# Another order of the same instructions in the gated linear attention of a two-layer decoder step

## What was changed

It moves calls in the lists of TensorE, ScalarE, VectorE, GpSimd and SyncE: ahead of the first pair, in the loop over pairs, and right behind it. No call is added, dropped or altered. The diff gives the lists of TensorE (first three hunks), ScalarE (next two) and VectorE, with the common indentation taken off; the lists of GpSimd and SyncE are cut.

```diff
@@ -828,34 +828,34 @@
     out_tile(6, S, lambda k: ogTS[:, k, :], lambda k: slotk(GO + k // 4)[:, k % 4, :], 8, PB())
+vg_unit(0, "V", 1, [6])
 vg_unit(0, "V", 0, [7])
-vg_unit(0, "V", 1, [6])
 r_unit(0, [3])
 vg_unit(1, "V", 0, [2])
 gate_unit(0)
-norm_t(5, 13, [6])
 vg_unit(1, "V", 1)
 vg_unit(2, "V", 1)
 cum_unit(0)
 gate_unit(1)
 vg_unit(2, "V", 0)
+norm_t(5, 13, [6])
+vg_unit(3, "V", 0)
+qk_unit(0, "q", 1)
+cum_unit(1)
+vg_unit(0, "G", 0)
+qk_unit(0, "q", 0)
 norm_t(5, 14, [6])
-vg_unit(3, "V", 0)
-cum_unit(1)
-qk_unit(0, "q", 1)
 qk_unit(0, "k", 1)
-qk_unit(0, "q", 0)
+qk_unit(0, "k", 0)
+vg_unit(3, "V", 1)
 norm_t(5, 15, [7])
-qk_unit(0, "k", 0)
-vg_unit(0, "G", 0)
-vg_unit(3, "V", 1)
 s_proj(0)
 kh_t(0)
 s_proj(1)
+s_proj(2)
 vg_unit(0, "G", 1)
-s_proj(2)
+vg_unit(1, "G", 0)
 vg_unit(1, "G", 1)
-vg_unit(1, "G", 0)
 s_proj(3)
 for p in range(NPAIR):
@@ -863,21 +863,21 @@
     first, more, early = p == 0, p + 1 < NPAIR, p + 2 < NPAIR
     js = SJ.get(p, ())
     at_unit(a)
+    if not more: filler()
     if more: vg_unit(n0, "G", 0)
+    ob_unit(a)
     if not more: filler()
-    ob_unit(a)
     sb_unit(a)
     if early: vg_unit(a + 4, "V", 0)
     at_unit(b_)
-    if not more: filler()
+    if len(js) > 0: s_kv(js[0])
     if more: r_unit(p + 1)
-    if len(js) > 0: s_kv(js[0])
     if not first: wo_unit(a - 1)
     if not first: norm_t(6, a - 2, PB())
     if more: gate_unit(n1)
+    if not more: filler()
     if early: vg_unit(a + 4, "V", 1)
     if more: gate_unit(n0)
-    if not more: filler()
     ob_unit(b_)
     sb_unit(b_)
     if len(js) > 0: s_o(js[0])
@@ -885,33 +885,33 @@
     if early: vg_unit(a + 5, "V", 0)
     if more: cum_unit(n0)
     if not more: filler()
-    if not more: s_og()
     if early: vg_unit(a + 5, "V", 1)
     if len(js) > 1: s_kv(js[1])
+    if not more: s_og()
+    if more: cum_unit(n1)
     wo_unit(a)
+    if more: qk_unit(p + 1, "q", 1)
+    if more: qk_unit(p + 1, "q", 0)
+    if len(js) > 1: s_o(js[1])
+    if more: qk_unit(p + 1, "k", 0)
     if not more: filler()
-    if more: cum_unit(n1)
-    if more: qk_unit(p + 1, "q", 0)
-    if more: qk_unit(p + 1, "q", 1)
-    if len(js) > 1: s_o(js[1])
     if not first: norm_t(6, a - 1, PB())
-    if more: qk_unit(p + 1, "k", 0)
     if more: qk_unit(p + 1, "k", 1)
     if len(js) > 2: s_kv(js[2])
+    if not more: s_wo()
+    if more: vg_unit(n0, "G", 1)
+    if more: vg_unit(n1, "G", 0)
+    if len(js) > 2: s_o(js[2])
+    if more: vg_unit(n1, "G", 1)
     og_t(b_)
-    if more: vg_unit(n0, "G", 1)
-    if len(js) > 2: s_o(js[2])
-    if more: vg_unit(n1, "G", 0)
-    if more: vg_unit(n1, "G", 1)
     if more: kh_t(p + 1)
-    if not more: s_wo()
 filler(1)
 s_chain(6, 0, PB())
 wo_unit(15)
 filler(1)
+s_chain(6, 1, PB())
 norm_t(6, 14, PB())
-s_chain(6, 1, PB())
 filler(1)
 s_chain(6, 2, PB())
 filler(len(fill) - 1)
@@ -1164,18 +1164,18 @@
 sq_in(5, 13, xof(5, 13))
 sq_in(5, 14, xof(5, 14))
 hbc(5, 13, xof(5, 13), free_hb(5, 13))
+exp_g(0)
+v_copy(1)
 sq_in(5, 15, xof(5, 15))
+ln_g(0)
 v_copy(0)
-v_copy(1)
-exp_g(0)
-ln_g(0)
+exp_E(0)
 hbc(5, 14, xof(5, 14), free_hb(5, 14))
-exp_E(0)
 v_copy(2)
+hbc(5, 15, xof(5, 15), free_hb(5, 15))
 exp_g(1)
 ln_g(1)
 v_copy(3)
-hbc(5, 15, xof(5, 15), free_hb(5, 15))
 exp_E(1)
 g_silu(0, 0)
 k_copy(0)
@@ -1192,44 +1192,44 @@
     if not more: filler()
     if more: g_silu(n0, 0)
     head_sq(a)
+    if not more: filler()
     if early: v_copy(a + 4)
+    s_bf(a)
     if not first: hbc(6, a - 2, xof(6, a - 2), free_hb(6, a - 2))
-    if not more: filler()
-    s_bf(a)
     if not first: sq_out(6, a - 1)
     if more: exp_g(n1)
+    if more: exp_g(n0)
     if more: ln_g(n1)
-    if more: exp_g(n0)
     if not more: filler()
     if more: ln_g(n0)
     head_sq(b_)
+    if early: v_copy(a + 5)
     if more: exp_E(n0)
+    if not first: sq_in(6, a - 1, xof(6, a - 1))
+    if more: exp_E(n1)
     if not more: filler()
-    if early: v_copy(a + 5)
-    if not first: sq_in(6, a - 1, xof(6, a - 1))
+    sq_out(6, a)
     if not first: hbc(6, a - 1, xof(6, a - 1), free_hb(6, a - 1))
-    sq_out(6, a)
     if not more: filler()
-    if more: exp_E(n1)
+    if not more: sq_out(6, S)
+    if more: g_silu(n0, 1)
     sq_in(6, a, xof(6, a))
-    if more: g_silu(n0, 1)
     if more: g_silu(n1, 0)
+    if more: g_silu(n1, 1)
+    s_bf(b_)
     if p == NPAIR - 2: s_head()
-    s_bf(b_)
-    if more: g_silu(n1, 1)
-    if not more: sq_out(6, S)
     if more: k_copy(p + 1)
 filler(1)
+sq_out(6, 15)
+hbc(6, 14, xof(6, 14), free_hb(6, 14))
 sq_in(6, S, Xq[:, :])
-hbc(6, 14, xof(6, 14), free_hb(6, 14))
-sq_out(6, 15)
 filler(1)
 filler(1)
 hbc(6, S, Xq[:, :], free_hb(6, S))
 sq_in(6, 15, xof(6, 15))
+hbc(6, 15, xof(6, 15), free_hb(6, 15))
 filler(len(fill))
-hbc(6, 15, xof(6, 15), free_hb(6, 15))
 for f, c in f_order()[12:]:
     silu_f(1, f, c)
 for t in ROWS[:-1]:
@@ -1630,86 +1630,86 @@
 ev(5, 12)
 out1(5, 13)
 out1(5, 14)
+out2(5, 14)
 out2(5, 13)
-out2(5, 14)
+out1(5, 15)
 in1(5, 13)
-out1(5, 15)
 out2(5, 15)
 r_copy(0)
+v_copy(1)
+in1(5, 15)
+v_copy(2)
+in1(5, 14)
 v_copy(0)
-in1(5, 15)
-in1(5, 14)
 ev(5, 13)
-v_copy(1)
-v_copy(2)
 q_ev(0, 1)
+q_ev(0, 0)
 k_ev(0, 1)
-ev(5, 15)
-q_ev(0, 0)
 k_ev(0, 0)
 v_copy(3)
+ev(5, 14)
 s_r()
 s_k()
-ev(5, 14)
 s_v()
+ev(5, 15)
 s_qm()
 s_zero()
 for p in range(NPAIR):
     a, b_, n0, n1 = 2 * p, 2 * p + 1, 2 * p + 2, 2 * p + 3
     first, more, early = p == 0, p + 1 < NPAIR, p + 2 < NPAIR
     js = SJ.get(p, ())
-    if not first: in1(6, a - 2)
     at_mask(a)
     if not more: filler()
     s_upd(a)
+    if not first: in1(6, a - 2)
+    if not more: filler()
+    at_mask(b_)
     head1(a)
-    at_mask(b_)
-    if not more: filler()
     if more: r_copy(p + 1)
+    if len(js) > 0: ss_upd(js[0])
     head2(a)
-    if len(js) > 0: ss_upd(js[0])
     if not first: ev(6, a - 2)
     if not first: out1(6, a - 1)
-    if not first: out2(6, a - 1)
     if early: v_copy(a + 4)
     if not more: filler()
     s_upd(b_)
+    if not first: out2(6, a - 1)
     if len(js) > 0: so_add(js[0])
     og_ev(a)
     head1(b_)
     if not first: in1(6, a - 1)
-    if not more: s_ogev()
     if len(js) > 1: ss_upd(js[1])
     if early: v_copy(a + 5)
+    head2(b_)
+    if not more: s_ogev()
     if not more: filler()
-    head2(b_)
     out1(6, a)
+    if not more: filler()
+    if more: q_ev(p + 1, 1)
     if more: q_ev(p + 1, 0)
-    if more: q_ev(p + 1, 1)
     if len(js) > 1: so_add(js[1])
-    out2(6, a)
-    if not more: filler()
+    if more: k_ev(p + 1, 0)
     if not first: ev(6, a - 1)
-    if more: k_ev(p + 1, 0)
     if more: k_ev(p + 1, 1)
     if len(js) > 2: ss_upd(js[2])
+    out2(6, a)
+    if len(js) > 2: so_add(js[2])
     og_ev(b_)
-    if len(js) > 2: so_add(js[2])
     if p == NPAIR - 2: s_head()
+in1(6, 14)
+out1(6, S)
 filler(1)
-out1(6, S)
-in1(6, 14)
 out2(6, S)
-filler(1)
 out1(6, 15)
 in1(6, S)
+filler(1)
 ev(6, 14)
+out2(6, 15)
 ev(6, S)
-out2(6, 15)
+in1(6, 15)
 filler(1)
 filler(len(fill) - 1)
-in1(6, 15)
 ev(6, 15)
 filler(1)
 for f, c in f_order()[12:]:
...
```

More of the change, by code:

```diff
@@ L1954, in prog_pool @@
             k_dec(0)
+            k_mask(0)
+            columns_mask()
             k_mask(1)
             q_cast(0)
-            k_mask(0)
-            columns_mask()
             for p in range(NPAIR):
@@ L1968, in prog_pool @@
                 if not first: pin(6, a - 1)
-                phead(b_)
                 if p == NPAIR - 2: bring_at(38)
                 if p == NPAIR - 3: bring_at(39)
+                phead(b_)
                 if more: el_copy(p + 1)
                 if len(js) > 1: s_nb(js[1])
+                if more: q_cast(p + 1)
                 pout(6, a)
+                if more: k_dec(p + 1)
                 if len(js) > 2: s_nb(js[2])
                 if p == NPAIR - 2: bring_at(41)
+                if p == NPAIR - 3: bring_at(40)
+                if len(js) > 2 and js[2] + 2 < 16: k_mask(js[2] + 2)
+                if p == NPAIR - 2: bring_at(42)
                 if len(js) > 1 and js[1] + 2 < 16: k_mask(js[1] + 2)
-                if more: k_dec(p + 1)
-                if p == NPAIR - 2: bring_at(42)
-                if len(js) > 2 and js[2] + 2 < 16: k_mask(js[2] + 2)
+                if p == NPAIR - 2: bring_at(43)
+                if p == NPAIR - 2: bring_at(44)
                 if p == NPAIR - 2: phead(S)
[L1982 to L1985, removed]
+            pout(6, S)
             pin(6, 14)
-            pout(6, S)
+            pin(6, S)
             pout(6, 15)
-            pin(6, S)
             bring_at(46)
             pin(6, 15)
+            bring_at(45)
             pad_gh()
-            bring_at(45)
             for i in range(47, 56):
@@ L2155, in prog_sp @@
                 js = SJ.get(p, ())
+                if not first: next_x(a)
                 if len(js) > 0: store_st(js[0])
-                if not first: next_x(a)
                 if not first: store_x(6, a - 1)
@@ L2160, in prog_sp @@
                 if len(js) > 1: store_st(js[1])
```

(4 more changed lines are left out.)

## The program it belongs to

```python
def gla_mixer(x, w_in, w_gate_up, b_gate, out_norm_g, w_out, s0):
    proj = x @ w_in
    q, k, v, g_out, r = jnp.split(proj, ...)
    log_a = jax.nn.log_sigmoid(r @ w_gate_up + b_gate) / GLA_GATE_NORMALIZER
    ...
    # S_t = diag(a_t) S_{t-1} + k_t^T v_t,  o_t = q_t S_t, in chunks
    o, S = gla_chunk_scan(qh, kh, vh, gh, s0)
    o = rms_norm(o, out_norm_g).reshape(B, L, GLA_VALUE_DIM)
    o = o * jax.nn.silu(g_out)
    return o @ w_out, S

def trunk(...):
    for i in range(DEPTH):
        h = rms_norm(x, norm_g[i, 0])
        m = mixer(h)                       # layer 1: gla_mixer
        x = x + rms_norm(m, norm_g[i, 1])
        h = rms_norm(x, norm_g[i, 2])
        x = x + rms_norm(swiglu(h, ffn_w13[i], ffn_w2[i]), norm_g[i, 3])
```

## Where the time went without the edit

| | |
|---|---|
| median of 3 runs | 1663.66 us (1662.73 to 1663.96) |
| profiled execution | 1664.55 us |
| span of the profiled execution, slowest core | 1662.9 us |
| spans of the other cores | 1659.0 to 1662.2 us |
| TensorE matmul busy | 1626.6 us (98%) |
| VectorE busy | 691.2 us (42%) |
| ScalarE busy | 529.0 us (32%) |
| GpSimd busy | 238.0 us (14%) |
| TensorE's share of the chain that ended last | 89% |

### One profiled run, no edit

The page is one execution under the profiler, slowest core; times in us unless marked ns, Lnnn a source line. Parts: engine busy times, 40 slices in busy tenths (PEclk is TensorE's granted clock), DMA queues, the critical chain, the costliest instruction groups (busy, mean ns, idle before and its releaser), DMA issues.

```text
span 1662.9 us, 29485 instructions; the slowest of 8 cores (1659.0 to 1662.9 us)
## 1 busy us (share of the span) xinstructions
PE 1626.6 (98%) x10060; PEld 893.9 (54%) x10060; DVE 691.2 (42%) x1245; ACT 529.0 (32%) x986; POOL 238.0 (14%) x352
## 2 busy tenths in 40 slices
PE   8999999999999999999999999998999999999998
PEld 5544665444655555544446556565555555555443
DVE  4787654454222222134434666666632222222222
ACT  4433333444111111133335555555431111111111
POOL 2223100111000000111112232233300000000000
PEclk9999999999999999999999999999999999999999
DMA  9885773346602321543295334338944211301232
GB/s 228 148 107 81 92 124 65 128 150 137 86 12 39 51 27 25 62 121 112 102 169 128 100 103 115 102 107 177 174 118 64 39 23 30 51 13 64 103 115 101
DMA packets 93872, 157.77 MB, mean 95 GB/s; under 512 B 7618, under 2 KB 62180, under 8 KB 93732
## 3 DMA queue, kind: packets, MB, share of 16 engines
q0 software_dynamic: 48736, 55.94, 24.9%
q1 hardware_dynamic: 44848, 99.89, 19.3%
q10 hardware_dynamic: 148, 0.05, 0.0%
HBM read 168.09 MB, written 43.71 MB: 127 GB/s over the span
## 4 chain that ended last, share of the span: by engine, by line
PE 89%; DVE 3%; ACT 2%; issue 2%; DMA 1%; POOL 1%; DVEq 0%; ACTq 0%; POOLq 0%
PE ps L562 19%; PE ps L567 18%; PE ps L503 11%; PE ps L509 11%; PE ps L463 7%; PE ps L689 6%; PE ps L369 6%; PE ps L675 3%; PE ps L331 2%; DMA slotk<-sg_w_in 1%; PE ps L613 1%; DVE ps L1247 1%; ACT hb L942 1%; PE ps L469 1%; PE ps L707 1%
## 5 line engine op out<-in xcount | busy, mean ns | idle before, releaser
L562 PE MATMUL ps<-hT,slot 128*128 128x512 bf16 (+2 forms) x1760 | 343.0, 338 | 0.9 <-DVE hT L1247 0.7
L567 PE MATMUL ps<-hT,slot 128*128 128x512 bf16 (+2 forms) x1760 | 343.0, 338 | 0.0
L1247 DVE TENSOR_TENSOR gh<-gh,ps 128x512 bf16<-128x512 bf16 (+2 forms) x220 | 128.4, 584 | 462.5 <-PE ps L567 457.8
L1040 ACT ACTIVATE gh<-ps 128x512 bf16<-128x512 f32 (+2 forms) x220 | 113.0, 514 | 474.2 <-PE ps L562 474.2
L567 PEld LDWEIGHTS ps<-hT,slot 128*128 128x128 bf16 x1760 | 172.2, 98 | 134.9
L562 PEld LDWEIGHTS ps<-hT,slot 128*128 128x128 bf16 x1760 | 171.7, 98 | 134.6 <-issue 2.0
L1754 POOL TENSOR_TENSOR stat<-stat,mhalf 128x1 f32<-128x1 f32 (+1 forms) x170 | 104.5, 620 | 695.7 <-DVE stat L1259 321.0
L503 PE MATMUL ps<-slotk,gh 128*128 128x512 bf16 x638 | 142.5, 379 | 0.0
L509 PE MATMUL ps<-slotk,gh 128*128 128x512 bf16 x638 | 142.4, 379 | 0.0
L942 ACT ACTIVATE hb<-ps 128x1024 bf16<-128x1024 f32 x60 | 61.1, 1018 | 198.9 <-PE ps L509 198.8
L463 PE MATMUL ps<-hT,slot 128*128 128x512 bf16 (+2 forms) x640 | 123.1, 338 | 1.2 <-DVE vg L1391 1.2
(11 more groups left out here) (233 smaller groups left out, 1650.4 us busy)
## 6 DMA issues: line engine op xcount, KB each, us to landing
xb<-xr SPq DMA_DIRECT2D x47, 512.0 KB, 4.0
xr<-xb SPq DMA_DIRECT2D x42, 512.0 KB, 3.2
slot<-ffn_w POOLq DMA_DIRECT2D x20, 1024.0 KB, 15.7
slotk<-ffn_w POOLq DMA_DIRECT2D x10, 1024.0 KB, 13.0
Sch<-st_in SPq DMA_DIRECT2D x16, 512.0 KB, 6.0
sts<-Sch SPq DMA_DIRECT2D x16, 512.0 KB, 3.8
xb<-xp SPq DMA_DIRECT2D x15, 512.0 KB, 4.3
yp<-xb SPq DMA_DIRECT2D x15, 512.0 KB, 2.6
```

The lines of the kernel that those rows point to most:

```text
L562: x = e.matmul(ps(b, n), slot(base + 2 * jj)[:, kc, fs], hT[:, kc, c0:c0 + n], start=kc == 0, stop=kc == 7)
L567: x = e.matmul(ps(b, n), slot(base + 2 * jj + 1)[:, kc, fs], hT[:, kc, c0:c0 + n], start=kc == 0, stop=kc == 7)
L1040: e.activation(out=gh[:, f, c0:c0 + n], in_=ps(bank["fa", li, f, c], n), func=AF.Silu).then_inc(*a_silu.up(("f", li, f, c)))
L1247: return e.tensor_tensor(out=out, in0=a, in1=b, op=op)
```

## On the chip

About level: a run takes 0.42% less time than it did.

The kernel after takes 1657.2 us (median of 7 runs, lowest 1656.58), the kernel before 1663.96 us in the same comparison (median of 7, lowest 1662.73). The ratio is 0.9958 with a 95% interval of 0.9948 to 0.9968: about 7 us faster, and inside the forecast range of 1650 to 1663 us. The medians are over all runs, and the ratios leave out those in which the cores of a die were granted a lower clock and took longer, which shifts most the kernel with three moves further down (1660.07 us over all its runs, 1659.07 us without them).

A forecast was written before the change was run, and what follows sets the result against it. TensorE was taken to bound the kernel, with only 19 us of gaps and about 7 us of clock to win; 3.5 + 1.5 + 0.5 + 0.5 + 2 = 8 us off 1663.7 gave 1656 us, 8 times in 10 between 1650 and 1663.

The forecast's parts named there:

- Middle pairs: Sample product's wait for the V copy, 4.6 us, nearly vanishes; later logarithm costs at most 0.59 us; 3.5 us won.
- Third states: Late pairs: third states move behind a second gate projection, which covers the 1.5 us wait for Snb.
- Late pair: Lb waits of 2.0 us at L809 stay about as they are, perhaps 0.5 us better.
- Ahead of the first pair: Gate still waits 2.5 us for rT; perhaps 0.5 us won by the later transposes.
- The clock: TensorE's granted clock in the attention: with fewer gaps, some 2 us come back.
- The other side: Eight pairs each wait about 1 us more at state product or transposes, clock drops: about 1668 us; slower 0.11.

The follow-up runs named there:

- the kernel with three moves: Against before: residual update behind V copy and state update, exponentials ahead of logarithms, third state's output product one gate projection later; 1660.07 us, ratio 0.9967.

## Looking back

### Why the prediction was right or wrong

The forecast was 1656 us with 8 us won, and 1657.2 us were measured, with 7 us won. The sum was right, the way to its largest term was not, and that this term came out near its size is luck.

**What bounds the kernel.** The prediction took TensorE's gaps in the attention, 19 of 365 us, and some 7 us of clock as all that a new order can win. That held: the busy time of each engine hardly moved, and the pairs of tiles there are what became shorter; ahead of the first pair and behind the last the median core won nothing.

**Middle pairs: right size, wrong step.** The step was: moving the residual update of VectorE behind the V copy removes 4.6 us of waits at the output product of a sample state, and the new order of ScalarE, both exponentials ahead of both logarithms, takes up to 0.59 us a pair of it back; 3.5 us net, which is 1.1 us off the 4.6 and not worked out further. With the residual update moved alone, the kernel before became only 0.12% faster (ratio 0.9988, 0.9979 to 0.9998) and its pairs 1 to 3 only 0.2 us shorter, because the next unit on TensorE, the transposes, then waited 4.5 us in all for the second logarithm. With both moves, and TensorE's list untouched, the pairs 1 to 4 fell from 39.4 us (39.8 in pair 4) to 38.7 us, which is their length after the whole change, and the kernel was 0.25% faster (ratio 0.9975, 0.9962 to 0.9987). So the new order of the exponentials was no cost but the larger part of the gain. The main cause of the measured outcome is this: in each middle pair TensorE needs two PSUM banks one right after the other, the first freed by VectorE's V copy and the next by ScalarE's second logarithm, both came late, and the change brings both releases forward. It is worth 3.8 us in the pairs 1 to 5 (199.62 to 195.81 us), of the 5.5 us that the whole change wins there.

What failed is that the second release was not looked up behind the first. Its price stood in the trace of before, here on core 5 (start, length, engine, line):

```profile
986.20 1.28 DVE L1272 SCALAR_TENSOR_TENSOR xb<-ps,stat,xb 128x1024 f32<-128x1024 f32 x1
...
987.40 0.68 DVE L1505 CAST Vt<-ps 128x512 bf16<-128x512 f32 x1
...
987.72 0.60 ACT L1077 ACTIVATE Lb<-ps 128x512 bf16<-128x512 f32 x1
...
988.44 0.29 PE L809 MATMUL ps<-Snb,Qm 128*32 128x256 bf16 x4 [0.84 <-DVE Vt L1505]
...
988.67 0.61 PE L331 MATMUL ps<-ident,og 128*128 128x128 bf16 x8
```

The sample product L809, held by the V copy L1505, started at 988.44 us and the transposes L331 behind it at 988.67 us; the second logarithm L1077, whose bank these transposes need, ended at 988.32 us (987.72 + 0.60). So the copy alone could bring the transposes forward by some 0.35 us at the most, an estimate from these times, and not by the 0.84 us of the wait. With the residual update moved alone they still started 0.25 us or more after that logarithm's end, so some 0.1 us was to be had at their start. By the same lines ScalarE's new order alone could give next to nothing, because the V copy would still hold the sample product; no run shows that by itself.

The prediction also counted the 0.59 us of an exponential as delay. The first logarithm does come later, and the state product's wait for it rose from 2.0 to 3.3 us in five pairs, 0.26 us a pair. But the second logarithm comes earlier by more, 0.49 us in each middle pair with the two moves. With the two logarithms put back into the old order, the ratio to before was 0.9964 (0.9951 to 0.9976) in place of 0.9958 (0.9948 to 0.9968), which overlap, but each of the pairs 1 to 4 grew by 0.24 to 0.29 us on the median core, and pairs 1 to 6 together by 2.3 us.

**Third states: right where it can be read.** The pairs 5 and 6 work a third sample state, whose output product waited for GpSimd's cast of that state to bf16 (Snb); 1.5 us were forecast from moving it behind one more projection. With this move alone the waits for the cast vanished on all cores, and pair 5 fell from 41.69 to 40.82 us. On top of the two moves above, it gave 0.88 us in pair 5. Pair 6 gave 0.51 us on the median core, but its length differs by about 2 us between cores, so that its share is not shown.

**Late pair: size not settled.** Half a microsecond was forecast for pair 6 beside the third state. Pair 6 won 1.68 us in all on the median core. Its wait of 2.0 us for the first logarithm stayed (2.3 us after), as forecast; the wait of 0.8 us at the transposes behind it went, by the order of ScalarE: with the old order put back it returned. The whole change wins 0.64 us in pair 5 and about 0.8 us in pair 6 beyond the three moves; the second lies within the spread of the cores. Both belong to moves that no run isolated, such as the second cumulative product ahead of the output projection; that is open.

**Ahead of the first pair: no gain on the median core, and a loss in pair 0.** 0.5 us were forecast, and the wait of the gate for rT was to stay at 2.5 us. Of this only 2.1 us lay ahead of the first pair, and they fell to 0.8 us; the other 0.46 us lay in pair 0 and rose to 0.76 us. What was won is lost again: the first pair starts at 896.78 us (896.96 before), and the first low-rank gate product now waits 1.8 us for a residual update, because two of these updates changed places. Pair 0 became 0.41 us longer in every kernel with TensorE's new list, and not with the old one. In it the low-rank gate product comes behind the key-value product of the sample state, TensorE waits 0.76 us for the copy of its result, and the V projection behind waits 0.66 us for the sample state.

One thing did change there that the medians hide. In the five kernels with the old order ahead of the first pair, the transposes L697 waited for GpSimd's Kh anywhere from nothing to 1.6 us, by core; in the three with the new order it was 0.35 or 0.36 us on every core. The metric is the slowest core, and in the profiled executions with the residual update alone, the third state alone and the two moves together this wait of 1.4 to 1.6 us fell on it. How much of the 7 us lies here is open.

**The clock: about right on the cores that lost it.** 2 us were forecast. Before, three of the eight cores (0, 3 and 7) spent 41.3 to 41.5 us in pair 4 and the other five 39.7 to 39.8 us. Windows of core 0 in that place, before and then after (stretch, length, busy us of PE, PEld, DVE, ACT, POOL, then the granted clock):

```profile
1066.00:1074.00 8.00, 6.38 (x35) 3.02 (x35) 4.78 (x9) 4.11 (x14) 0.22 (x1) 0.79 0.64 190
```

```profile
1062.00:1070.00 8.00, 7.10 (x51) 4.02 (x51) 6.48 (x12) 6.57 (x17) 1.52 (x2) 1.00 0.31 100
```

The waits of TensorE just before, and the slow matmuls behind them, on core 0 of before:

```profile
1066.45 0.38 PE L731 MATMUL ps<-Vt,Ktok 128*128 128x256 bf16 x2 [0.41 <-ACT Lb L1077]
1068.04 0.29 PE L809 MATMUL ps<-Snb,Qm 128*32 128x256 bf16 x4 [1.21 <-DVE Vt L1505]
...
1068.81 3.23 PE L689 MATMUL ps<-slot,hT 128*128 128x512 bf16 x8
```

The eight matmuls took 1.89 us at a clock of 1.00, as on core 1 in the same place. In stretches of 1 us the granted clock was 1.00 up to 1069 us, then 0.60, 0.50 (the lower of its two levels), 0.50 and 0.70, and 1.00 again from 1073 us. A clock of 0.79 over 8 us is a loss of about 1.7 us (0.21 of 8, an estimate), and two of the three cores that have it, 0 and 7, are the slowest of that execution. After the change all eight cores pass pair 4 in 38.7 us at a clock of 1.00.

The runs show what this drop hangs on. In the profiled executions of the three kernels in which the residual update stands ahead of the V copy, 7 of 24 cores have it in pair 4, where the sample product waits 0.94 to 1.21 us for the copy; in the five kernels in which it stands behind, the one with that move alone among them, none of 40 has it. Why the same wait costs the clock on some cores and not on others is open. In pair 6 the clock still falls as before: 0.68 in one stretch of 10 us on the slowest core of after, 0.66 on that of before.

**The other side.** The feared new waits of 1 us in each pair did not come: the state product's rose by 0.26 us, and the transposes of the normalised casts in the pairs show none.

### What to carry to other kernels

Where buffers are taken in a ring and engines run fixed lists, a wait that ends last may hide another that ends a little earlier. Before pricing a move, look at what the next unit on the bounding engine needs and when that is released; the gain is at most the distance to the second release, and both moves may be needed for either to pay. Here the first move took away a wait of 0.84 us and shortened the pair by 0.2 us; with the second it was 0.7 us. A move that delays one release is no loss by itself: here it cost 0.26 us a pair at one bank and won more at the next.

### What the runs showed of the hardware

Two pairs of dependent operations on ScalarE were faster when they were interleaved. In the old order (exponential, logarithm, exponential, logarithm; each logarithm reads what the exponential before it wrote, 128x512, and waits for it by a semaphore) the starts were 985.36, 986.09, 986.58 and 987.32 us on one core of the kernel with the residual update moved alone: 0.73 and 0.74 us from an exponential to its own logarithm, and 0.49 us from a logarithm to the next exponential, which does not depend on it. From the first start to the last end this is 2.56 us (987.32 + 0.60 - 985.36). With both exponentials first, in the kernel after, it is 2.07 us (985.46 to 986.44 + 1.09), 0.5 us less for the same four operations, and the second release comes that much earlier.

The Trainium skill, in "ScalarE: Activation LUTs", section "What ACT_TABLE_LOAD costs", says that successive ACTIVATEs overlap by about 93 ns. The trace agrees for the independent ones: two exponentials together took 1.07 us, and one alone 0.58 us, so 0.09 us overlap. The Trainium skill, in the same "ScalarE: Activation LUTs", section "Table sets: the hidden batching unit", names a set that holds both exp and ln, so that going from one to the other needs no load; the trace agrees, with one table load of 1.28 us ahead of the four operations in either order. So the gain of the interleaving is not one of table loads.
